# Expert rows of a decoder layer summed into one row per token in memory by accumulating scatters, in place of two rows per token added by loads

### Which function is being tuned?

```python
h2 = x*(1+scale2)+shift2
for e in range(N_EXPERTS):
    he = jax.nn.silu(h @ w_e_gate[e]) * (h @ w_e_up[e])
    y = y + gate[..., e:e + 1] * (he @ w_e_down[e])     # gate is nonzero for two experts of a token
x = layer_norm(ALPHA * x + (1 + gate2) * y, ln2_g, ln2_b)
```

### What does the change do?

The rows of a token's two experts now go to one row, which SyncE fills with zeros from an appended part of the constants early in the kernel. Every scatter adds to what is there. GpSimd waits ahead of the first scatter of each expert until all earlier scatters have landed. The accumulating loads at the end and the scatters of zeros for the kept blocks (L1041) are gone. VectorE gates tile 0 at block step 47, adds it to the residual at step 48, gates tile 1 at step 49 and tile 2 after the last step; GpSimd gates tiles 3 and 4. Tile 1 is added by the identity matmul on TensorE too, in place of the addition on VectorE.

```diff
@@ SyncE, ahead of its waits for the pages
+                    zeros = con_d[:, K_ALL:K_ALL + D].unsqueeze(1)
+                    sp.dma_start(y_d[0:SLEN].rearrange("(p n) d -> p n d", p=P), zeros.broadcast_to([P, SLEN // P, D])).then_inc(ev("y_zeroed"), 16)
+                    sp.dma_start(y_d[2 * SLEN:2 * SLEN + P].unsqueeze(1), zeros).then_inc(ev("y_zeroed"), 16)
@@ SyncE, ahead of the loads of the tiles
         sp.wait_ge(ev("hid_full"), FIRST[NE - 1])
-        sp.wait_ge(ev("g2_in"), 32 * KEPT)
         for done_ in stored_by(SENT):
             sp.wait_ge(*done_)
@@ GpSimd, in kept_rows
-            pool.indirect_dma_start(quarters, bass.IndirectOffsetOnAxis(ints[:, I_DEST + c:I_DEST + c + 1], 0), ZERO[:, 0:256], None).then_inc(ev("g2_in"), 16)
@@ GpSimd, the scatters
             pool.wait_ge(ev("yo_up"), d + 1)
-
-            pool.indirect_dma_start(quarters, bass.IndirectOffsetOnAxis(ints[:, I_DEST + d:I_DEST + d + 1], 0), YR[:, yr_of(d), :], None).then_inc(stored(d)[0], 16)
+            if d == 0:
+                pool.wait_ge(ev("y_zeroed"), 32)
+            elif d == FIRST[turn_of[d]]:
+
+                for done_ in stored_by(d):
+                    pool.wait_ge(*done_)
+            pool.indirect_dma_start(quarters, bass.IndirectOffsetOnAxis(ints[:, I_DEST + d:I_DEST + d + 1], 0), YR[:, yr_of(d), :], None,
+                                    compute_op=ALU.add).then_inc(stored(d)[0], 16)
@@ GpSimd, the end
-        pool.wait_ge(ev("g2_in"), 32 * KEPT)
-        for done_ in stored_by(SENT):
-            pool.wait_ge(*done_)
-        for t in range(NT):
+        pool.wait_ge(ev("rows2_in"), 64)
+        for t in (3, 4):
             n = rows_of(t)
             pool.wait_ge(ev(f"tile_in{t}"), 32)
-            pool.dma_start(GAT[0:n, t, :], y_d[SLEN + t * P:SLEN + t * P + n, :], accum_op=ALU.add).then_inc(ev(f"pair_in{t}"), 16)
+            pool.tensor_tensor(GAT[0:n, t, :], GAT[0:n, t, :], BG2[0 if t < 4 else 1][0:n], ALU.mult).then_inc(ev("last_gated"), 1)
@@ VectorE, list_up (one operation more) and kept_tokens (four fewer) leave out the second rows
@@ VectorE, pair_gated and the block steps
-            dve.wait_ge(ev(f"pair_in{t}"), 16)
+            dve.wait_ge(ev(f"tile_in{t}"), 32)
...
+            if b == NBLK - 2:
+                pair_gated(0)
+            if b == NBLK - 1:
+                pair_added(0)
             if b == NBLK:
-                pair_gated(0)
-                pair_added(0)
-        pair_gated(1)
-        pair_added(1)
+                pair_gated(1)
+        pair_gated(2)
         for t in range(NT):
...
-            if t + 2 < NT:
-                pair_gated(t + 2)
@@ TensorE, the sums of the tiles
-                                     start=k == 0, stop=k == KEPT - 1 and t < 2)
-            if t >= 2:
-                pe.wait_ge(ev("pairs_gated"), t + 1)
+                                     start=k == 0, stop=k == KEPT - 1 and t == 0)
+            if t >= 1:
+                pe.wait_ge(*((ev("pairs_gated"), t + 1) if t < 3 else (ev("last_gated"), t - 2)))
                 for c in range(4):
                     last = pe.matmul(sum_banks(t)[0:n, c, :], ident[0:n, 0:n], GAT[0:n, t, 256 * c:256 * c + 256], start=False, stop=True)
```

More of the change, by code:

```diff
@@ L367, in build @@
     h2_d = nc.dram_tensor("h2", [NTOK, D], F32).ap()
-    y_d = nc.dram_tensor("expert_rows", [2 * SLEN + P * (KEPT + 1), D], F32).ap()
+    y_d = nc.dram_tensor("expert_rows", [2 * SLEN + P, D], F32).ap()
     y2_d = nc.dram_tensor("further_rows", [2 * SLEN + P, D], F32).ap()
@@ L456, in build_in @@
     WSL, DST, CND, LIST, LTMP, DBLK = WSD[:, 0, :], WSD[:, 1, :], WSD[:, 2, :], V(A_H2T, NHI), V(A_H2T + 32, NHI), V(A_H2T + 64, 4 * TILES)
+    TOKENS = V(A_H2T + 120, NHI)
     CGE, CBLK = V(A_H2T + 256, NHI, NB), V(A_H2T + 448, 4 * TILES)
-    KTOK, KTMP, KOFF = V(A_H2T + 192, KEPT), V(A_H2T + 200, KEPT), V(A_H2T + 208, KEPT, NT)
+    KTOK, KOFF = V(A_H2T + 192, KEPT), V(A_H2T + 208, KEPT, NT)
     WGAB = V(r0 + 821, 2 * NT)
@@ L536, in build_in @@
     far_stored = lambda i, p: (ev(f"yo_out{p}"), i * 16 + stored(max(d for d in range(SENT) if d % YRS == p))[1])
-    stored_by = lambda n: [stored(max(d for d in range(n) if d % YRS == z)) for z in range(YRS)]
+    stored_by = lambda n: [stored(max(d for d in range(n) if d % YRS == z)) for z in range(min(n, YRS))]
     tile_behind = {max(4 * g - 2, 3): g for g in range(1, TILES)}
@@ L888, in _ @@
         sp.wait_ge(ev("hid_full"), FIRST[NE - 1])
-        sp.wait_ge(ev("g2_in"), 32 * KEPT)
         for done_ in stored_by(SENT):
             sp.wait_ge(*done_)
-        with sp.If(nov > 0):
-            sp.wait_ge(ev("biasb"), 16 * (5 + NOV + 1))
         for t in range(NT):
@@ L1060, in _ @@
         with pool.If(nov > 0):
-            pool.wait_ge(ev("g2_in"), 32 * KEPT)
-            for done_ in stored_by(SENT):
-                pool.wait_ge(*done_)
[L1064 to L1067, removed]
             pool.dma_start(y2_d[0:2 * SLEN].rearrange("(p n) d -> p n d", p=P),
                            ZERO.unsqueeze(1).broadcast_to([P, 2 * SLEN // P, D])).then_inc(ev("biasb"), 16)
[L1070 to L1074, removed]
-        for t in range(NT):
+            pool.wait_ge(ev("biasb"), 16 * (5 + 1))
+        pool.wait_ge(ev("rows2_in"), 64)
+        for t in (3, 4):
             n = rows_of(t)
             pool.wait_ge(ev(f"tile_in{t}"), 32)
-            pool.dma_start(GAT[0:n, t, :], y_d[SLEN + t * P:SLEN + t * P + n, :], accum_op=ALU.add).then_inc(ev(f"pair_in{t}"), 16)
+            pool.tensor_tensor(GAT[0:n, t, :], GAT[0:n, t, :], BG2[0 if t < 4 else 1][0:n], ALU.mult).then_inc(ev("last_gated"), 1)
         with pool.If(nov > 0):
@@ L1090, in _ @@
                     pool.wait_ge(ev("yo_up"), NBLK + s + 1)
-                    pool.wait_ge(ev("g2_in"), 16 * (2 * KEPT + s + 1))
+                    pool.wait_ge(ev("g2_in"), 16 * (KEPT + s + 1))
                     yo = YO[:, s % 2, :]
@@ L1104, in _ @@
                     pool.dma_start(X1[0:n, t, :], y2_d[a:a + n, :], accum_op=ALU.add).then_inc(ev(f"pair_in{t}"), 16)
-                    pool.wait_ge(ev(f"pair_in{t}"), 16 * (second + 2))
+                    pool.wait_ge(ev(f"pair_in{t}"), 16 * (second + 1))
             pool.sem_inc(ev("further_added"), 1)
@@ L1967, in list_up @@
             link(ts(LTMP, LIST, SLEN + 0.5, -float(SLEN), ALU.is_gt, ALU.mult))
-            link(stt(LTMP, LIST, -1.0, LTMP, ALU.add, ALU.add))
-            link(ts(LTMP, LTMP, 0.0, None, ALU.max))
+            link(stt(TOKENS, LIST, -1.0, LTMP, ALU.add, ALU.add))
+            link(ts(LTMP, TOKENS, 0.0, None, ALU.max))
             link(dve.tensor_copy(ints[:, I_L + 1:I_L + NHI], LTMP[:, 1:NHI]))
@@ L1972, in list_up @@
             link(ts(LTMP, LIST, 0.0, con[:, K_LEFT:K_LEFT + 1], ALU.is_equal, ALU.mult))
-            link(stt(DST, LIST, -1.0, LTMP, ALU.add, ALU.add))
-            done(dve.tensor_copy(ints[:, I_FAR:I_FAR + NOV], DST[:, TILES:NHI]))
+            done(tt_(DST, TOKENS, LTMP, ALU.add))
+            link(stt(LTMP, LIST, -1.0, LTMP, ALU.add, ALU.add))
+            link(dve.tensor_copy(ints[:, I_FAR:I_FAR + NOV], LTMP[:, TILES:NHI]))
             link(ts(LTMP, CND, 4.0, 3.0, ALU.mult, ALU.add))
@@ L2010, in result_up @@
                 dve.wait_ge(ev("yo_up"), SENT)
-                dve.wait_ge(ev("g2_in"), 32 * KEPT)
+                dve.wait_ge(ev("g2_in"), 16 * KEPT)
             dve.wait_ge(ev("dn_full"), d + 1)
@@ L2029, in kept_tokens @@
             link(ts(KTOK, DBLK[:, SENT:NBLK], con[:, K_QTR:K_QTR + 1], 0.25, ALU.subtract, ALU.mult))
[L2030 to L2035, removed]
+            link(ts(KTOK, KTOK, -float(TS), None, ALU.add))
             link(tt_(KOFF, KTOK.unsqueeze(2).broadcast_to([P, KEPT, NT]), RCON[:, R_HI:R_HI + NT].unsqueeze(1).broadcast_to([P, KEPT, NT]), ALU.subtract))
@@ L2647, in constants @@
 def constants():
-    c = np.zeros((P, K_ALL), np.float32)
+    c = np.zeros((P, K_ALL + D), np.float32)
     p, f = np.arange(P)[:, None], np.arange(P)[None, :]
@@ L2676, in constants @@
     c[:, K_N + R_HI:K_N + R_LO] = TS * np.arange(NHI + 1)
-    c[:, K_N + R_LO:] = np.arange(TS) - TS
+    c[:, K_N + R_LO:K_ALL] = np.arange(TS) - TS
     return c
```

### What did one profiled run look like?

How to read it: one execution, slowest core, us unless ns; L and a number is a source line. 1 busy time by engine, 2 the same in 40 slices (tenths; PEclk the granted TensorE clock), 3 DMA queues, 4 the chain that set the end, 5 groups by cost and what they waited for, 6 DMA issues and landing times.

```text
span 1045.5 us, 23523 instructions
## 1 busy us (share of the span) xinstructions
PE 1003.7 (96%) x9535; PEld 722.8 (69%) x9535; DVE 548.0 (52%) x1381; ACT 198.9 (19%) x474; POOL 254.4 (24%) x284
## 2 busy tenths in 40 slices
PE   6999999999999999899999999999999999999995
PEld 5777777567776767567777764577876678667764
DVE  2122999983367888967446715587133121011137
ACT  2110112113232333232211100111111111111104
POOL 0100003634121223132435610001212122421123
PEclk9999999999999999999999999977999999999998
DMA  9964744644505215114081338243899999899995
GB/s 300 327 135 138 220 163 151 214 165 150 203 11 174 69 51 178 40 30 124 12 213 49 121 116 337 71 191 111 326 390 404 351 396 411 323 392 396 394 267 113
DMA packets 94003, 214.98 MB, mean 206 GB/s; under 512 B 23572, under 2 KB 48407, under 8 KB 89797
## 3 DMA queue, kind: packets, MB, share of 16 engines
q1 hardware_dynamic: 78388, 186.20, 50.0%
q0 software_dynamic: 6672, 19.67, 6.4%
q10 hardware_dynamic: 8841, 7.64, 2.6%
HBM read 201.12 MB, written 16.92 MB: 209 GB/s over the span
## 4 chain that ended last, share of the span: by engine, by line
PE 86%; DVE 6%; DMA 3%; issue 3%; ACT 1%; ACTq 0%; SPq 0%; POOL 0%; POOLq 0%; DVEq 0%
PE banks L2121 37%; PE banks L2540 15%; PE banks L2562 8%; PE banks L2135 6%; PE banks L2155 5%; PE banks L2125 3%; DMA arena<-in_w_ada 2%; PE banks L2243 1%; DMA arena<-expert_rows 1%; PE banks L2549 1%; PE banks L2522 1%; PE banks L2173 1%; PE banks L2371 1%; PE banks L2412 1%; DVE arena L1460 1%
## 5 line engine op out<-in xcount | busy, mean ns | idle before, releaser
L2121 PE MATMUL banks<-arena 128*128 128x288 f32 (+6 forms) x1774 | 427.9, 396 | 4.6 <-PE banks L2243 1.7
L2121 PEld LDWEIGHTS banks<-arena 128*128 128x128 f32 (+1 forms) x1774 | 318.0, 191 | 107.4 <-issue 30.2
L2540 PE MATMUL banks<-arena 128*32 128x256 f32 x3136 | 186.3, 380 | 1.8 <-issue 1.8
L2540 PEld LDWEIGHTS banks<-arena 128*32 128x32 f32 x3136 | 129.1, 109 | 47.3 <-issue 4.1
L2049 DVE TENSOR_TENSOR arena<-arena,banks 128x128 f32<-128x128 f32 x49 | 14.1, 288 | 220.0 <-ACT arena L1354 219.7
L2562 PE MATMUL banks<-arena 128*32 128x256 f32 x1568 | 101.8, 379 | 2.2 <-issue 1.9
L1052 POOL DMA_INDIRECT expert_rows<-arena,ints x44 | 43.0, 977 | 195.4 <-ACT arena L1365 191.3
L994 POOL TENSOR_SCALAR arena<-arena 128x288 f32<-128x288 f32 x46 | 45.4, 987 | 168.1 <-ACT arena L1276 101.8
L1431 DVE SCALAR_TENSOR_TENSOR arena<-arena 128x512 f32<-128x512 f32 x120 | 81.9, 742 | 0.0
L2562 PEld LDWEIGHTS banks<-arena 128*32 128x32 f32 x1568 | 61.4, 109 | 23.2 <-issue 6.7
L2135 PE MATMUL banks<-arena 128*128 128x288 f32 x256 | 65.1, 409 | 1.0 <-DVEq L1449 1.0
(11 more groups left out here) (325 smaller groups left out, 1026.6 us busy)
## 6 DMA issues: line engine op xcount, KB each, us to landing
arena<-in_w_e_gate SPq DMA_DIRECT2D x16, 2048.0 KB
arena<-in_w_e_up SPq DMA_DIRECT2D x16, 2048.0 KB
arena<-in_w_e_down SPq DMA_DIRECT2D x16, 2048.0 KB
arena<-in_w_ada SPq DMA_DIRECT2D x8, 2048.0 KB, 9.7
arena<-in_w_in SPq DMA_DIRECT2D x8, 2048.0 KB, 9.8
arena<-in_w_ada SPq DMA_DIRECT2D x8, 1024.0 KB, 11.6
arena<-in_x_prompt SPq DMA_DIRECT2D x8, 512.0 KB, 7.2
arena<-in_w_in SPq DMA_DIRECT2D x14, 256.0 KB, 8.8
```

The lines of the kernel that those rows point to most:

```text
L2121: last = pe.matmul(out, a, b, start=k == 0, stop=k == len(pairs_) - 1)
L2540: last = pe.matmul(out, HG[:, g % 2, k, a:a + BLK], both_weights(i, k, c), start=k == 0, stop=k == KT - 1)
```

### How fast was the old version?

| | before |
|---|---|
| median of 3 runs | 1037.85 us (1037.19 to 1040.3) |
| the profiled execution, its time | 1047.34 us |
| its span in the profile | 1045.5 us |
| granted TensorE clock, mean | 0.983 |
| TensorE (PE) busy | 1003.7 us, 96% |
| VectorE (DVE) busy | 548.0 us, 52% |
| GpSimd (POOL) busy | 254.4 us, 24% |
| ScalarE (ACT) busy | 198.9 us, 19% |
| chain that ended last, by engine | PE 86%, DVE 6%, DMA 3%, issue 3% |

### Did it help?

Change in run time: +0.69%.

| | before | after |
|---|---|---|
| median of 5 runs each | 1039.91 us (1037.19 to 1041.19) | 1046.6 us (1045.13 to 1047.93) |
| ratio to before | | 1.0069, 95% interval 1.0049 to 1.0089 |
| profiled execution, its time / span | 1047.34 / 1045.5 us; a second one 1040.32 / 1038.4 us | 1045.13 / 1043.3 us |

What follows compares the result with a forecast made beforehand. TensorE was taken to bound the kernel up to 1016 us. At the end +0.75 us, about 0.2 us more and 0.1 to 0.2 us less made +0.7 us: 1038.5 us, 8 times in 10 between 1036.5 and 1042.

Steps and rivals of the forecast that it cites:

- Adding scatters land 1 us later, and the waits ahead of the experts do no harm: At the last scatter: tile 0 should be there at 1008 or 1009 us even if an adding scatter lands 1 us later.
- the sum that gave 1038.5 us: TensorE's end: +0.75 us of idle time given back, about 0.2 us more for VectorE's addition, minus 0.1 to 0.2 us lag: +0.7 us.
- The 5.54 us of the one plain scatter: Landing time of the last scatter in the run before, first piece of the path to tile 0 at 1015.3 us.
- the strongest way to a slower kernel: Late adding scatters under weight loads back up into TensorE, 0.4 us for each of 14 experts, about 1044 us; slower by over 0.3%: 0.20.
- The lag would come out through the four result buffers, if at all: Ahead of each expert, the wait for late adding scatters would back up through the four result buffers into TensorE.
- Tile 0 is there before it is wanted: At the end: tile 0 at 1008 or 1009 us, not 1015.3 us, gated by VectorE in a gap between two blocks.
- TensorE paces the tiles before and after, and the end is 0.7 us longer: At the end: TensorE's tile sequence of 4.26 to 4.45 us stays, VectorE no longer paces the tiles; +0.7 us.
- 0.75 us left of them: Tile 1's 2.00 us of identity matmuls, less TensorE's idle 0.29 us before the last kept block and 0.96 us before tile 2.
- The tail behind it, called unchanged: The stretch behind tile 4 at the end of the kernel was forecast to stay unchanged.
- Two gates on GpSimd are in time: Tiles 3 and 4: gates of about 2.8 us start near 1013 us, ready before TensorE wants them even at double that.

### Why was the prediction wrong?

The main cause of the slower time is that adding scatters land late and GpSimd waits for them. ScalarE writes the results of each block to one of four buffers, GpSimd scatters them from there, and ahead of each expert it waits until all earlier scatters have landed. With adding scatters this took 14.9 us in the median (9.8 to 17.3 us) from the last scatter of an expert to the first of the next; with plain ones and the same waits 9.0 us. TensorE passes a block in 5.85 us in the mean (274.79 us for 47), so an expert of two blocks gives GpSimd 11.7 us and one of three 17.5 us, and it needed about 16.8 and 18.6 us, 14.9 us and 1.9 us for each further scatter. Ten of the 14 experts have two or three blocks; in those of four and five it caught up again. From block 22 on ScalarE often found no free result buffer, and once, at block 31, it waited 12.36 us, longer than TensorE could do without it: TensorE stood for 4.84 us, and then its granted clock was 0.50 for about 2 us more. That is 6.5 us in the one profile of the changed kernel, and the medians differ by 6.7 us (1046.6 and 1039.91 us). The runs bear the cause out in part. With the waits and plain scatters the ratio to the kernel before is 1.001 (0.9991 to 1.0029), against 1.0069 (1.0049 to 1.0089) for the change: the adding is needed for the loss. With adding scatters and no waits it is 1.0041 (1.0022 to 1.006), and the intervals overlap: that much of the loss may come from the adding without any wait and from the new end. With plain scatters, no waits and the new end it is 1.0029 (1.0004 to 1.0053).

Point by point:

- **Adding scatters land 1 us later, and the waits ahead of the experts do no harm.** This is the step that failed: the sum that gave 1038.5 us has no term for the waits, and its 1 us was not read from anything. Under the weight loads an adding scatter landed in 12.1 us in the median and a plain one, with the same waits, in 6.8 us, 5 us later and not 1; without waits it was 10.8 and 7.4 us. The 5.54 us of the one plain scatter that the forecast started from were of the last scatter, when the weight loads were ending (277 GB/s, 402 GB/s just before); the last adding scatter of the changed kernel landed in 3.79 us, at 78 GB/s. So the landing at the end said nothing of the landing in the stage of the waits. The same backing-up was named as the strongest way to a slower kernel, with 0.4 us for each of 14 experts and 1044 us. Its mechanism was right, its shape was not: nothing was lost in the first 33 blocks, while the lag came and went, and then 6.5 us at one place.
- **The lag would come out through the four result buffers, if at all.** They were not the only limit. With six buffers ScalarE's waits for scatters fell from 73.3 to 15.6 us and none of them reached TensorE, but TensorE waited 5.31 us for a gather of token rows that stood behind the waits in GpSimd's queue; that kernel took 1048.61 us.
- **Tile 0 is there before it is wanted.** In the changed kernel VectorE waited 3.93 us for it and gated it at 1008.48 us, behind the flip of block 47 (the short matmuls with which TensorE turns that block's hidden rows, 1007.28 us) and not ahead of it, and TensorE waited 0.96 us. The waits had put off the last three scatters as well: they went out at 996.86 to 1000.59 us, one upon the other, the last 6.7 us ahead of the flip of block 47, where it was 14.5 us in the kernel before.
- **TensorE paces the tiles before and after, and the end is 0.7 us longer.** The end was 0.74 us longer from the flip of block 47, but that was luck: it was not by the terms of the sum (which add up to 0.75 to 0.85 us, not 0.7). TensorE ended 1.17 us later (26.29 us behind that flip, 25.12 us before), and all of that lies ahead of the first tile, with the 0.96 us wait in it. From its first sum to its last matmul it took 19.38 us, and 19.37 us before, so that 2.00 us of identity matmuls more cost nothing in the sum of this stretch, where the forecast had 0.75 us left of them. The tail behind it, called unchanged, was 0.43 us shorter (9.73 us for 10.16 us).
- **Two gates on GpSimd are in time.** They were, and their size was right (5.67 us for the two, 2.8 us each forecast), but their cost to VectorE was left out. In the changed kernel's timeline both start at 1014.57 us, and VectorE's gate of tile 2 beside them takes 3.22 us instead of 1.22 us:

```profile
1014.57 5.67 POOL L1074 TENSOR_TENSOR arena<-arena 128x1024 f32<-128x1024 f32 x2 [12.42 <-DMA arena<-expert_rows]
1014.78 3.22 DVE L2017 TENSOR_TENSOR arena<-arena 128x1024 f32<-128x1024 f32 x1
```

  There it ended before it was needed. With plain scatters and no waits the tiles arrived earlier, the gates met VectorE's addition for tile 0 and TensorE waited 1.65 us; with the gates on VectorE the wait was gone, and from the flip of block 47 to the end it took 35.14 us and not 36.7 us, in one profile each. The Trainium skill, "SBUF — State Buffer", section "Who interferes with whom", says that a VectorE instruction with two SBUF inputs contends with a GpSimd instruction that reads SBUF. The traces agree: 2.76 and 3.22 us beside the gates, 1.22 us without.

The Trainium skill, "DMA: Bandwidth & Descriptors", section "Rules for kernel authors", says that an accumulating DMA reads its destination and writes it later, with nothing holding the bytes in between, so that another access must wait for its semaphore. By that rule the waits belong to the design with one row for a token. No run here adds to a shared row without them.

Still open: why an adding scatter lands later under weight loads. The profile's DMA queue q0 (software_dynamic) had 8160 packets with adding scatters and 3943 with plain ones, both without waits, for 12.59 and 12.20 MB, and they took 20.5% and 12.1% of the time of the 16 DMA engines (735 to 1000 us); whether the number of packets, their reads or the queue makes the delay was not told apart. Open too is how the stall is spread over other executions, since each changed kernel has one profile. And it is open what makes the ratio of 1.0041 with adding and no waits: its one profile loses 3.9 us where TensorE stood for 4.68 us ahead of an expert, 2.3 us with plain scatters, and it has the gates on GpSimd and the larger zeroing besides.

### What carries over to other kernels?

A wait put into an in-order queue is to be priced by the landing time in the stage where it stands, under that stage's other transfers, and not by a transfer read at the quiet end. Add it up over the queue: if waits and issues of a round take longer than the round of the busy engine, the lag builds up unseen until buffers run out, or until something else that stands in that queue comes late. Before building on one profile, compare its time with the median of the runs; here it was 1047.34 us beside 1039.91 us.

### What did the runs show of the hardware?

- An adding scatter of 128 rows of 1 KB occupied GpSimd for 1.56 us, a plain one for 0.97 us.
- With weight loads beside them, 13 gaps from the last scatter of an expert to the first of the next had a median of 14.9 us with adding and 9.0 us without. From issue to landing the medians were 12.1 us (adding, with waits), 10.8 us (adding, no waits), 6.8 us (plain, with waits) and 7.4 us (plain, no waits). When all transfers together moved 78 GB/s an adding scatter landed in 3.79 us.
- The weights of an expert (`up`, 2 MB) landed in 15.0 us in the median beside adding scatters without waits, in 12.3 us beside adding ones with waits, and in 12.4 us beside plain ones without waits (735 to 1010 us).
- After TensorE had stood for 4.84 us its granted clock was 0.50 from 932 to 934 us, 0.79 from 934 to 936 us and then 1.00, which added 1.5 us to the wait. After it had stood for 4.68 us, in the kernel with adding scatters and no waits, 64 matmuls took 5.11 us at a granted clock of 0.50 and then 0.68; after 2.28 us, with plain scatters, they took 3.67 us at 1.00.
- Two gates of 1024 columns each on GpSimd (5.7 us) stretched VectorE's operations of 1.22 us beside them to 2.76 and 3.22 us.
